# Local attention of tiles 4 to 7: a unit of its own for the oldest key tile, and units of four tiles

## The edit

For tiles 4 to 7 the five-tile window unit is split. A new unit, `old`, takes the scores of the oldest key tile for the four heads of a half; VectorE adds the mask, keeps them in SBUF (where the mask lay before), and takes their extreme. The two window units of the half then hold scores of four key tiles and take one score slot each, in turn; their exponentials read the oldest tile's part from SBUF. They still have ten probability tiles and three chunks: the first is copied by ScalarE, the other two by VectorE. The window units of tile 4, which were not crossed, are crossed now. Eight mask copies on GpSimd go away.

```diff
@@ UNITS and slots
             for half in range(2):
+                if kind == "win" and i >= 4:
+                    UNITS.append(("old", i, half, [(r, g) for r in (2 * half, 2 * half + 1) for g in range(G)], k0, 1, len(GROUPS)))
...
-            if nb > 4:
+            if nb > 4 and kind != "win":
                 SLOTS.append((0, 1))
             else:
                 SLOTS.append((toggle,))
...
-        TURNS_BACK = [kind in ("sel", "win") and i >= 5 for kind, i, half, last in GROUPS]
+        TURNS_BACK = [kind == "sel" and i >= 5 or kind == "win" and i >= 4 for kind, i, half, last in GROUPS]
@@ TensorE
             if kind == "win" and i >= 4:
-                return [(0, k0 + 1, 4), (512, k0, 1)]
+                return [(0, k0 + 1, 4)]
...
-            if before >= 0:
-                pe.wait_ge(s_exp, EXP0[before] + 2 if split else EXP0[before + 1])
+            if before >= 0 and OLD[before]:
+                pe.wait_ge(s_old, sum(OLD[:before + 1]))
+            elif before >= 0:
+                pe.wait_ge(s_exp, EXP0[before] + 2 if split or MANY[before] and not TWO[before] else EXP0[before + 1])
@@ ScalarE
+                    sc = BTX[:, R * g + r, 256:384] if kind == "win" and lo else PSF[:, o + lo:o + hi]
...
-            early = lambda v: v < N and len(SLOTS[v]) == 1 and len(SLOTS[v - 1]) == 1
+            early = lambda u, v: len(SLOTS[v]) == 1 and len(SLOTS[u]) == 1
             expo(0)
-            for u in range(N):
-                if early(u + 1):
-                    expo(u + 1)
+            for u, v in zip(WHOLE, WHOLE[1:] + [None]):
+                if v is not None and early(u, v):
+                    expo(v)
                 for c in CH_OF[u]:
                     for og in OUT_AT[c]:
                         out_copy(og)
                     if BY_A[c]:
                         evac(act, c, lambda o, i: act.activation(o, i, ACT.Copy), s_evA)
-                if u + 1 < N and not early(u + 1):
-                    expo(u + 1)
+                if v is not None and not early(u, v):
+                    expo(v)
@@ VectorE
+            def oldest(u):
+                _, i, half, heads, k0, nb, og = UNITS[u]
+                dve.wait_ge(s_qk, QK0[u + 1])
...
+                kept = BTX[:, :, 256:384].rearrange("p (g r) c -> p g r c", g=G)[:, :, 2 * half:2 * half + 2, :]
+                dve.tensor_tensor(kept, scores(u, 0, 0, 1024).rearrange("p (g r c) -> p g r c", g=G, c=P)[:, :, 0:2, :],
+                                  wmask.rearrange("p (g r c) -> p g r c", g=1, r=1).to_broadcast([P, G, 2, P]), ALU.add)\
+                    .then_inc(s_old, 1)
+                dve.wait_ge(s_old, sum(OLD[:u + 1]))
+                dve.tensor_reduce(EM[:, 4 * half:4 * half + 4].rearrange("p (r g) -> p g r", g=G), kept, AX, ALU.min)\
+                    .then_inc(s_mx, 1)
...
+                kept = kind == "win" and i >= 4
+                near = {"cmp": 64, "mla": P, "sel": min(256, P * nb), "win": min(256, P * nb)}[kind]
+                far = 0 if kind == "cmp" else P * (nb - kept) - near
...
+                    if kept:
+                        r2 = heads[0][0] % 2
+                        dve.tensor_tensor(nm, nm, EM[:, 4 * half + 2 * r2:4 * half + 2 * r2 + 2], ALU.min).then_inc(s_mx, 1)
```

More of the change, by code:

```diff
@@ L257, in build @@
         NM2 = small(2)
+        EM = small(8)
         NM = small(16).rearrange("p (s g) -> p s g", s=2)
@@ L1501, in pool_prep @@
             pool.wait_ge(s_fl, 4)
-            for h in range(H):
-                pool.tensor_copy(BTX[:, h, 256:384], wmask).then_inc(s_btw, 1)
             pool.memset(VM[:, :, :, 128:129], 2.0).then_inc(s_one, 1)
@@ L1551, in build @@
                 holds[s] = u
-            PSLOTS.append([(turn + n) % 4 for n in range(len(SLOTS[u]))])
+            PSLOTS.append([(turn + n) % 4 for n in range(0 if kind == "old" else 2 if nb > 4 else 1)])
             PPREV.append([pholds[p] for p in PSLOTS[u]])
-            turn += len(SLOTS[u])
+            turn += len(PSLOTS[u])
             for p in PSLOTS[u]:
                 pholds[p] = u
-            EX0.append(EX0[u] + len(heads))
+            EX0.append(EX0[u] + (0 if kind == "old" else len(heads)))
         TWO = [len(s) == 2 for s in SLOTS]
+        MANY = [unit[5] > 4 for unit in UNITS]
+        OLD = [unit[0] == "old" for unit in UNITS]
+        WHOLE = [u for u in range(N) if not OLD[u]]
+        NTH = [sum(not old for old in OLD[:u]) for u in range(N)]
         QK0, EXP0 = [0], [0]
@@ L1561, in build @@
             QK0.append(QK0[u] + (2 if TWO[u] else 1))
-            EXP0.append(EXP0[u] + (4 if TWO[u] else len(UNITS[u][3])))
+            EXP0.append(EXP0[u] + (0 if OLD[u] else 4 if MANY[u] else len(UNITS[u][3])))
         QK_AT = {u: [v for v in range(N) if max(PREV[v]) == u] for u in range(-1, N)}
@@ L1566, in build @@
         for u, (kind, i, half, heads, k0, nb, og) in enumerate(UNITS):
-            tiles = 2 if kind == "cmp" else len(heads) * nb
+            tiles = 2 if kind == "cmp" else 0 if kind == "old" else len(heads) * nb
             CH_OF.append([])
@@ L1590, in head_at @@
                 return 1024 * SLOTS[u][0] + 64 * gi
+            if OLD[u]:
+                return 1024 * SLOTS[u][0] + 512 * (gi % 2) + P * (gi // 2)
             return 1024 * gi if len(SLOTS[u]) == 2 else 1024 * SLOTS[u][0] + 512 * gi
@@ L1612, in exps_for @@
                 return EXP0[u + 1]
-            if TWO[u]:
+            if MANY[u]:
                 return EXP0[u] + max(gi + (2 if n >= 4 else 0) for gi, n in map(place, range(t0, t0 + nt))) + 1
@@ L1631, in build @@
         s_rc, s_cf, s_pl, s_pz = (sem(f"s_at_{n}") for n in ("rc", "cf", "pl", "pz"))
+        s_old = sem("s_at_old")
         s_alone = sem("s_alone")
@@ L1689, in pe_scores @@
                         keys = KSELT if kind == "sel" else KWINT
-                        mm = pe.matmul(scores(u, gi, o, o + P * n), QT[rg, r, q], keys[rg, ks], start=True, stop=True)
+                        mm = pe.matmul(scores(u, gi, o, o + P * n), QT[64 * g:64 * g + 64, r, q], keys[64 * g:64 * g + 64, ks],
+                                       start=True, stop=True)
                 if TWO[u] or m == len(runs) - 1:
@@ L1775, in expo @@
                 kind, i, half, heads, k0, nb, og = UNITS[u]
+                at = NTH[u] % 2
                 n = 64 if kind == "cmp" else P * nb
@@ L1782, in expo @@
                         act.wait_ge(s_trc, room_for(u, gi))
+                    r, g = heads[gi]
+                    sc = BTX[:, R * g + r, 256:384] if kind == "win" and lo else PSF[:, o + lo:o + hi]
                     if crossed(u):
-                        slot = 2 * (heads[gi][0] % 2) + heads[gi][1] + (4 if lo else 0)
+                        slot = 2 * (r % 2) + g + (4 if lo else 0)
                         if og >= 4:
                             act.wait_ge(s_fin, og - 3)
-                        act.activation(probs(u, gi, lo, hi), PSF[:, o + lo:o + hi], ACT.Exp, bias=NM[:, u % 2, gi:gi + 1],
+                        act.activation(probs(u, gi, lo, hi), sc, ACT.Exp, bias=NM[:, at, gi:gi + 1],
                                        scale=-1.0, accum_out=TOT[og % 4][:, slot:slot + 1]).then_inc(s_exp, 1)
                         continue
-                    act.activation(probs(u, gi, lo, hi), PSF[:, o + lo:o + hi], ACT.Exp,
-                                   bias=NM[:, u % 2, gi:gi + 1], scale=-1.0).then_inc(s_exp, 1)
+                    act.activation(probs(u, gi, lo, hi), sc, ACT.Exp, bias=NM[:, at, gi:gi + 1], scale=-1.0).then_inc(s_exp, 1)
             def out_copy(og):
@@ L1822, in dve_attention @@
             far_count = [0]
+            def oldest(u):
+                _, i, half, heads, k0, nb, og = UNITS[u]
+                dve.wait_ge(s_qk, QK0[u + 1])
+                past = [v for v in WHOLE if UNITS[v][0] == "win" and UNITS[v][1:3] == (i - 1, half)] if i > 4 else []
+                if past:
+                    dve.wait_ge(s_exp, EXP0[past[-1] + 1])
+                kept = BTX[:, :, 256:384].rearrange("p (g r) c -> p g r c", g=G)[:, :, 2 * half:2 * half + 2, :]
[5 more added lines that the diff above has]
+                    .then_inc(s_mx, 1)
+                far_count[0] += 1
             def extremes(u):
+                if OLD[u]:
+                    return oldest(u)
                 kind, i, half, heads, k0, nb, og = UNITS[u]
                 dve.wait_ge(s_qk, QK0[u] + 1)
[L1827 to L1832, removed]
+                if NTH[u] >= 2:
+                    dve.wait_ge(s_exp, EXP0[WHOLE[NTH[u] - 1]])
+                nm = NM[:, NTH[u] % 2, 0:len(heads)]
+                kept = kind == "win" and i >= 4
+                near = {"cmp": 64, "mla": P, "sel": min(256, P * nb), "win": min(256, P * nb)}[kind]
+                far = 0 if kind == "cmp" else P * (nb - kept) - near
                 if far:
@@ L1848, in extremes @@
                     dve.wait_ge(s_mx, far_count[0])
+                    if kept:
```

(14 more changed lines are left out.)

## The program it belongs to

```python
def window_attend(q, q_pos, k, v, k_pos, rel_bias):
    scale = HD_A ** -0.5
    s = jnp.einsum('bntgrd,bnsgd->bngrts', q, k).astype(jnp.float32) * scale
    dist = q_pos[:, :, None] - k_pos[:, None, :]
    ...
    bias = rel_bias[rel_bucket(dist)].reshape(n, t, sk, G_A, R_A).transpose(0, 3, 4, 1, 2)
    valid = (dist >= 0) & (dist < WINDOW) & (k_pos[:, None, :] >= 0)
    p = masked_softmax(s + bias[None], valid[None, :, None, None])
    return jnp.einsum('bngrts,bnsgd->bntgrd', p.astype(v.dtype), v)
```

## The kernel as it stood

| | before |
|---|---|
| median of 3 runs | 1117.63 us (1115.32 to 1119.17) |
| profiled execution, its own time | 1116.44 us |
| span of the profile | 1114.3 us |
| mean granted clock of TensorE | 0.987 |
| busy: TensorE matmul, weight load | 1074.0 us (96%), 768.0 us (69%) |
| busy: VectorE, ScalarE, GpSimd | 618.8 us (56%), 359.9 us (32%), 88.9 us (8%) |
| chain that ended last, by engine | PE 84%, issue 8%, VectorE 3%, ScalarE 1% |

### Profiler output for the unedited kernel

The page is one execution under the profiler, slowest core; times in us unless marked ns, Lnnn a source line. Parts: engine busy times, 40 slices in busy tenths (PEclk is TensorE's granted clock), DMA queues, the critical chain, the costliest instruction groups (busy, mean ns, idle before and its releaser), DMA issues.

```text
span 1114.3 us, 22552 instructions
## 1 busy us (share of the span) xinstructions
PE 1074.0 (96%) x8364; PEld 768.0 (69%) x8364; DVE 618.8 (56%) x1613; ACT 359.9 (32%) x875; POOL 88.9 (8%) x192
## 2 busy tenths in 40 slices
PE   6899999999999999998999999999999999999997
PEld 2455599998886687777876766764545476777775
DVE  0635323463423477767676666742324588888883
ACT  0422001121112475545455555631112123333330
POOL 0210100110000111100101010011000200000000
PEclk8999999999999999999999999999999999999997
DMA  9933260011006230000000000005794367788881
GB/s 350 314 114 95 79 204 2 16 35 56 1 1 123 55 106 1 1 1 1 2 1 2 1 1 1 1 1 120 162 316 150 135 220 267 268 273 290 276 216 57
DMA packets 96612, 120.25 MB, mean 108 GB/s; under 512 B 31569, under 2 KB 65380, under 8 KB 95480
## 3 DMA queue, kind: packets, MB, share of 16 engines
q1 hardware_dynamic: 96504, 118.81, 34.5%
HBM read 104.41 MB, written 14.36 MB: 107 GB/s over the span
## 4 chain that ended last, share of the span: by engine, by line
PE 84%; issue 8%; SPq 3%; DVE 3%; ACT 1%; DMA 1%; POOL 0%; ACTq 0%; POOLq 0%; DVEq 0%
PE PS L548 19%; PE PS L2047 10%; PE PS L1736 7%; PE PS L1714 7%; PE PS L1690 6%; PE PS L540 4%; PE PS L2549 3%; PE PS L1677 3%; PE PS L1711 3%; PE PS L2511 2%; PE PS L2562 2%; PE PS L1686 2%; PE PS L1242 1%; PE PS L647 1%; SPq L376 1%
## 5 line engine op out<-in xcount | busy, mean ns | idle before, releaser
L548 PE MATMUL PS<-AR 128*128 128x256 f32 (+2 forms) x896 | 219.7, 403 | 0.0
L548 PEld LDWEIGHTS PS<-AR 128*128 128x128 f32 x896 | 167.8, 190 | 45.2 <-issue 6.2
L1736 PE MATMUL PS<-CA,AR 128*128 128x128 f32 x704 | 112.2, 282 | 0.2 <-ACT AR L1790 0.2
L2047 PE MATMUL PS<-AR 128*128 128x512 f32 x256 | 112.3, 592 | 0.0
L962 DVE TENSOR_TENSOR AR<-PS,AR 128x256 f32<-128x256 f32 (+2 forms) x80 | 36.2, 453 | 134.0 <-PE PS L548 133.9
L1806 ACT ACTIVATE AR<-PS 128x512 f32<-128x512 f32 (+1 forms) x108 | 58.2, 546 | 138.6 <-PE PS L1736 137.9
L1736 PEld LDWEIGHTS PS<-CA,AR 128*128 128x128 f32 x704 | 77.9, 144 | 34.9 <-issue 25.8
L1714 PE MATMUL PS<-AR 128*128 128x65 f32 (+1 forms) x768 | 99.6, 270 | 0.0
L1714 PEld LDWEIGHTS PS<-AR 128*128 128x128 f32 x768 | 94.2, 192 | 0.2
L1790 ACT ACTIVATE AR<-PS,SM_ 128x512 f32<-128x512 f32 (+4 forms) x208 | 83.6, 475 | 17.8 <-DVE SM_ L1871 10.2
L2047 PEld LDWEIGHTS PS<-AR 128*128 128x128 f32 x256 | 47.5, 190 | 54.0 <-issue 54.0
(11 more groups left out here) (360 smaller groups left out, 1574.3 us busy)
## 6 DMA issues: line engine op xcount, KB each, us to landing
AR<-in_cache_nsa SPq DMA_DIRECT2D x128, 256.0 KB, 4.7
AR<-in_cache_mla SPq DMA_DIRECT2D x128, 96.0 KB, 3.6
AR<-in_x_prompt SPq DMA_DIRECT2D x16, 512.0 KB, 4.6
AR<-in_w_ada SPq DMA_DIRECT2D x3, 2048.0 KB, 11.8
AR<-in_w_in SPq DMA_DIRECT2D x6, 1024.0 KB, 8.7
AR<-in_w_ada SPq DMA_DIRECT2D x8, 512.0 KB, 4.4
AR<-in_w_out SPq DMA_DIRECT2D x4, 1024.0 KB, 11.4
AR<-in_w_out SPq DMA_DIRECT2D x2, 2048.0 KB, 17.5
```

The costliest lines, as they stand in the source:

```text
L548: mm = pe.matmul(bank[:, 0:WIDE[g]], tokens[:, k, :], w, start=(fresh and k == 0), stop=(last and k == 3), skip_group_check=True)
L1736: mm = pe.transpose(PS[:, 4 + c % 2, P * (t - t0):P * (t - t0) + P], tile(u, t), ident)
L2047: mm = pe.matmul(PS[0:n, 2 + 2 * (m % 2) + c, :], YTO[m % 2][:, f, 0:n], weights[:, f, 512 * c:512 * c + 512], start=(f == 0), stop=(f == 7))
```

## A guess before measuring

The prediction took TensorE, with short waits, to bound the kernel where the change acts. It summed 3 x 1.7 + 0.4 = 5.5 us a tile, 22 us over four tiles, to 1140 us, with a range of 1129 to 1147 us.

## On the chip

Run time went up by 3.1%.

| | before | after |
|---|---|---|
| median | 1116.47 us (4 runs, 1112.96 to 1119.17) | 1151.11 us (4 runs, 1150.95 to 1152.01) |
| ratio to before, 95% interval | | 1.0314 (1.0283 to 1.0345) |
| span of the profile | 1114.3 us | 1149.1 us |
| mean granted clock of TensorE | 0.987 | 0.973 |

A forecast was written before the change was run, and what follows sets the result against it.

The forecast's parts named there:

- ScalarE's order makes TensorE wait inside a unit, three times in a tile: Window units, tiles 4 to 7: the next unit's four exponentials precede the first chunk's copy, so TensorE waits in three of four units.
- A unit with such a wait takes 6.4 us instead of 4.74: Three of four window units per tile: waiting for the next unit's whole softmax makes each take 6.4 us, not 4.74.
- the forecast terms: Waiting window unit: scores to first exponential 2.68 us, four exponentials 2.05, copy 0.60, third transposes to next scores 1.07.
- The whole sum is in the upper clock: Tiles 4 to 7: the 22 us sum used durations from the kernel before, with no clock term; the prediction left this unstated.
- Scores of the oldest tile, masks and minima add 0.4 us a tile: Tiles 4 to 7: the other scores, masks and minima add an estimated 0.4 us to each tile.
- The rival: Tiles 4 to 7: early exponentials keep the copy on time; shed waits and weight loads gain some 6 us, 1111.5 us; chance 0.07.

## Review

### Why the direction and the mechanism were right and the size was not

The kernel went from 1116.5 to 1151.1 us, 34.6 us slower. **The main cause:** with window units in one score slot each, ScalarE took the next unit's four exponentials before it copied the first chunk of the present one, and the transposes of the third chunk need the PSUM bank that this copy empties. With that one condition of ScalarE's order put back, and everything else of the change kept, the kernel took 1117.2 us, the same as before (ratio 0.9987 to 1.0041).

The prediction said this, and it said 1140 us, 22 us slower, with a range that ended at 1147 us. Point by point:

- *ScalarE's order makes TensorE wait inside a unit, three times in a tile.* Right: TensorE waited twelve times for that copy, 24.2 us in total, where there were no such waits.
- *A unit with such a wait takes 6.4 us instead of 4.74.* Right for the full clock, within some tenths. With 14 transposes that serve nothing put into each of these waits, the clock stayed up, and the three stretches of tile 5 with a wait, from scores to next scores, took 6.76, 6.38 and 6.66 us. The second of them went by the forecast terms: 2.68 us from the scores to the first exponential, 2.11 us to the copy, 0.64 us to the transposes, 0.95 us to the next scores. From a tile's first window scores to the scores of its latent attention, the four tiles of that kernel sum to 99.18 us, 22.98 us more than the 76.20 us before; 22 us were forecast.
- *The whole sum is in the upper clock.* This assumption, which the prediction did not state, is the step that failed: every duration came from a stretch in which TensorE was busy and its clock at the upper level, and the sum had no term for what the waits do to that clock. After them the granted clock fell to its lower level, 0.51 over 6.6 us in tile 5, and scores that took 1.13 us took 2.08 us. The next unit's softmax starts from those scores, so that the slower clock lay on the very chain that TensorE was waiting for. The same sum over the four tiles is 107.61 us with the change and 99.18 us with its waits filled, so that the missing term is 8.4 us. The medians with and without the filling, 34.6 and 26.5 us over their kernels before, differ by 8.1 us; this is a rougher figure, as the two profiles also differ by 4.2 us ahead of this stage. The Trainium skill, "TensorE: Matmul & The Clock Gate", section "What's actually happening", has the lower level as the default state, which activity lifts; the trace agrees in that added work, and not less work, brought the clock back (0.94 to 0.99 over the stage).
- *Scores of the oldest tile, masks and minima add 0.4 us a tile.* This was somewhat too small: the oldest tile's scores need a slot that the last selected unit frees only with its fourth exponential, and the stretch ahead of the window units, which the sum above leaves out, grew by 1.03 us in tile 5 (6.45 against 5.42 us), 0.67 us each in tiles 6 and 7 and 0.05 us in tile 4, 2.4 us together.

The late copy at the full clock, the slower clock and this stretch make 23.0 + 8.4 + 2.4 = 33.8 us of the 34.2 us by which the stage of tiles 4 to 7 grew between the two profiles.

The rival, that the exponentials run far enough ahead and some 6 us are gained, failed at its condition: the next unit's scores are written only one unit ahead, and in tile 5 the third unit's exponentials began about 0.9 us after the second unit's first chunk was ready. But its gain did not come either where the late copies were taken away. With the copy ahead of the exponentials again, the window stretches sum to 75.59 us, 0.6 us less than before: waits for exponentials stayed (0.5 us at the third unit and at the latent scores of tile 5), and the stretch ahead of the window units took back more than that, 2.4 us. What crossing tile 4's units gives by itself was not measured; that tile's window stretch became 0.25 us shorter.

That VectorE's extra work makes the loss is ruled out: in that kernel, at 1117.2 us, all of it is done, 625.2 us of busy time against 618.8 us before.

Moving only the copy to another engine, with no engine's load changed, gives the same answer from another side. With VectorE copying the first chunk and ScalarE the second, the kernel took 1129.3 us, and the waits at the third transposes were for VectorE, 1.0 us on average instead of 2.0 us.

### What to carry to other kernels

When a unit is put in a smaller slot, look at every rule that asks how large its slot is: here "one slot" also meant "take the next unit's exponentials first", a rule that was harmless while such units had at most two chunks and not with three chunks on two banks. An in-order engine should do the work that frees a buffer for the bottleneck before the work that waits for something not yet there; the Trainium skill, "PSUM — Partial Sum Buffer", section "Engine vs sequencer instructions", calls ScalarE's queue strict first in, first out, and the trace agrees: ScalarE waited for VectorE through about the last 0.9 us of an idle stretch of 3.85 us with that copy ready to be made, and the copy began another 2.11 us later, behind the exponentials. And price the waits of a busy TensorE twice: once as waits, and once for the slower clock behind them (here 23.0 and 8.4 us).

### What the runs showed of the hardware

- After two waits of 1.90 and 2.56 us, with TensorE at work between them, the granted clock was 0.51 over 6.6 us in tile 5. In tile 7 of the same run waits of 2.56 and 2.57 us, with work between them, left it at 1.00. With the first chunk's copy on VectorE, TensorE's waits in tile 5 were 1.44, 0.79, 0.79 and 0.96 us, and the clock stayed at 1.00 in the window units of all four tiles. The length of the waits alone does not tell what the clock will do.
- Work that serves nothing can pay: 14 transposes (1.75 us) inside each of twelve waits took some 8 us off the kernel.
- The clock also differs where the programs hardly do. At the start of the attention TensorE waited 1.21 us in the profile before and 1.22 us in that after; then the granted clock from 390 to 400 us was 1.00 in the one and 0.50 in the other. The two timelines are level at 388.17 us, and 5.2 us apart at the scores that begin at 455.84 us in the one and 461.03 us in the other. Likewise, after the same wait of 1.97 us in tile 4's selected attention the scores took 2.32 us in the kernel before and 1.35 us in the kernel with the copy put back. Why the clock differed is not settled here.
